# A hybrid encoder layer on eight cores: each weight chunk of the feed-forward part as two 512 KB transfers

**Profile.** The page is one execution under the profiler, slowest core; times in us unless marked ns, Lnnn a source line. Parts: engine busy times, 40 slices in busy tenths (PEclk is TensorE's granted clock), DMA queues, the critical chain, the costliest instruction groups (busy, mean ns, idle before and its releaser), DMA issues.

```text
span 706.5 us, 8470 instructions; the slowest of 8 cores (700.9 to 706.5 us)
## 1 busy us (share of the span) xinstructions
PE 672.8 (95%) x3008; PEld 453.8 (64%) x3008; DVE 587.5 (83%) x850; ACT 554.1 (78%) x878; POOL 0.2 (0%) x4
## 2 busy tenths in 40 slices
PE   9998999999999999999989999999999888889887
PEld 5776777777778887655556666566665545445543
DVE  3668679998977655689989999999998888888986
ACT  4863958888777555679999999999997878778874
POOL 0000000000000000000000000000000000000000
PEclk9999999999999999999999999999999999999999
DMA  8995675555744699999999999999999999999993
GB/s 231 323 325 186 221 247 187 173 186 182 228 138 169 210 329 321 312 332 335 346 348 335 341 332 346 342 338 336 341 344 343 339 334 340 342 339 330 346 337 110
DMA packets 29383, 203.91 MB, mean 289 GB/s; under 512 B 3419, under 2 KB 3419, under 8 KB 5467
## 3 DMA queue, kind: packets, MB, share of 16 engines
q1 hardware_dynamic: 29341, 203.37, 85.7%
HBM read 202.83 MB, written 0.52 MB: 288 GB/s over the span
## 4 chain that ended last, share of the span: by engine, by line
PE 45%; DMA 28%; DVE 17%; ACT 6%; issue 2%; SPq 1%; ACTq 0%; DVEq 0%
DMA w_raw<-w_up_dram 19%; DVE w_low L789 13%; PE acc L1096 9%; PE acc L1098 8%; PE acc L1097 8%; DMA w_raw<-w_in_dram 5%; DMA w_raw<-w_down_dram 5%; PE side L1096 4%; PE side L1098 4%; PE side L1097 4%; ACT w_high L502 4%; PE acc L1323 2%; DVE up_conv L935 1%; ACT up_conv L502 1%; ACT up_middle_tap L502 1%
## 5 line engine op out<-in xcount | busy, mean ns | idle before, releaser
L789 DVE TENSOR_TENSOR w_low<-w_raw,w_high 128x1024 fp32r<-128x1024 f32 x374 | 439.7, 1219 | 83.8 <-ACT w_high L502 81.5
L502 ACT ACTIVATE w_high<-w_raw 128x1024 fp32r<-128x1024 f32 (+1 forms) x378 | 383.8, 1056 | 91.7 <-PE acc L1098 37.8
L1096 PE MATMUL side<-w_high,h_high 128*66 128x512 f32 (+1 forms) x448 | 178.5, 398 | 10.2 <-DVE w_low L789 10.1
L1097 PE MATMUL side<-w_low,h_high 128*66 128x512 f32 (+1 forms) x448 | 176.2, 393 | 0.0
L1098 PE MATMUL side<-w_high,h_low 128*66 128x512 f32 (+1 forms) x448 | 175.9, 393 | 0.0
L1096 PEld LDWEIGHTS side<-w_high,h_high 128*66 128x66 f32 (+1 forms) x448 | 62.7, 140 | 59.7 <-DVE w_low L789 25.1
L1096 PE MATMUL acc<-w_high,h_high 128*128 128x512 f32 x240 | 95.0, 396 | 3.3 <-DVE w_low L789 3.3
L1098 PE MATMUL acc<-w_high,h_low 128*128 128x512 f32 x240 | 94.3, 393 | 0.0
L1097 PE MATMUL acc<-w_low,h_high 128*128 128x512 f32 x240 | 94.2, 393 | 0.0
L1098 PEld LDWEIGHTS side<-w_high,h_low 128*66 128x66 f32 (+1 forms) x448 | 62.7, 140 | 40.9
L1323 PE MATMUL acc<-w_high,hidden_parts 128*128 128x512 f32 x176 | 73.8, 420 | 12.3 <-DVE w_low L789 12.2
(11 more groups left out here) (144 smaller groups left out, 506.6 us busy)
## 6 DMA issues: line engine op xcount, KB each, us to landing
w_raw<-w_up_dram SPq DMA_DIRECT2D x88, 1024.0 KB, 28.4
w_raw<-w_down_dram SPq DMA_DIRECT2D x43, 1024.0 KB, 31.8
w_raw<-w_in_dram SPq DMA_DIRECT2D x39, 1024.0 KB, 6.6
w_raw<-w_out_dram SPq DMA_DIRECT2D x16, 1024.0 KB, 11.3
x_first<-x_t_dram SPq DMA_DIRECT2D x4, 512.0 KB, 10.5
x_raw<-x_t_dram SPq DMA_DIRECT2D x4, 512.0 KB, 21.3
w_raw<-w_in_dram SPq DMA_DIRECT2D x2, 512.0 KB, 9.2
w_raw<-w_down_dram SPq DMA_DIRECT2D x2, 512.0 KB, 30.6
```

What stands on the lines that cost most here:

```text
L502: return nc.scalar.activation(*args, **kwargs)
L789: v.tensor_tensor(w_low[:, u % SPLITS, :], raw(u // 2)[:, HALF * half:HALF * (half + 1)], w_high[:, u % SPLITS, :].bitcast(F32), ALU.subtr ...
L1096: mm(bank, high(j), wh, start=first and j == 0, stop=False)
L1097: mm(bank, high(j), wl, start=False, stop=False)
```

**Timings so far.**

| what | before |
|---|---|
| median of 3 runs | 709.42 us (708.22 to 709.55) |
| the profiled execution: time / span of its slowest core | 708.29 us / 706.5 us |
| spans of the eight cores | 700.9 to 706.5 us |
| TensorE matmul, VectorE, ScalarE busy | 95%, 83%, 78% of the span |
| DMA, mean over the span | 289 GB/s |
| chain that ended last | PE 45%, DMA 28%, DVE 17%, ACT 6% |
| ScalarE's waits for w_up and w_down chunks, 300 to 700 us | 18.9 us in 22, 11.7 us in 15 |
| w_up, w_down: 1 MB loads, median from issue to landing | 28.4 us, 31.8 us |

**Reference program.**

```python
def conv_ffn(h, w_up, ffn_dw_w, ffn_dw_b, w_down):
    u = h @ w_up                                  # 2048 -> 2 * 5632
    u = depthwise_conv_seq(u, ffn_dw_w, ffn_dw_b) # 3 taps over the rows
    g = u[..., :FFN_DIM]
    val = u[..., FFN_DIM:]
    return (jax.nn.silu(g) * val) @ w_down        # 5632 -> 2048

def reference(x, norm1_g, w_in, ...):             # x: 1 x 512 x 2048, float32
    h = rmsnorm(x, norm1_g)
    u = h @ w_in                                  # 2048 -> 5120
    a_out = conformer_conv_group(u[..., :2 * CONV_CH], ...)
    b_out = dilated_attention_group(u[..., 2 * CONV_CH:], q_norm_g, k_norm_g)
    x = x + jnp.concatenate([a_out, b_out], axis=-1) @ w_out
    h2 = rmsnorm(x, norm2_g)
    return x + conv_ffn(h2, w_up, ffn_dw_w, ffn_dw_b, w_down)
```

**Change tried.** Every chunk of the feed-forward part (not only the last chunk) is loaded by two transfers, one for each half of its columns: 128 rows of 4 KB each. The first half counts up a new semaphore of the slot, `half_arrived`, the second the slot's `w_arrived`. ScalarE waits for the first ahead of the chunk's first unit, and for the second ahead of its second unit. The condition on which SyncE fetches into a slot stays as it was, and so do the chunks ahead of the feed-forward part.

```diff
-        last_in, tables_ready, zeros_ready = (sem(n) for n in ("last_in", "tables_ready", "zeros_ready"))
+        half_arrived = [sem(f"half_arrived{k}") for k in range(SLOTS)]
+        halves_before = [sum(slots[b][0] == slots[c][0] for b in range(C_FFN, c)) for c in range(CHUNKS)]
+        tables_ready, zeros_ready = (sem(n) for n in ("tables_ready", "zeros_ready"))
...
-                elif c == CHUNKS - 1:
-
-                    sp.dma_start(raw(c)[:, 0:HALF], w[kg, n][:, 0:HALF]).then_inc(last_in, 16)
+                elif c >= C_FFN:
+
+                    sp.dma_start(raw(c)[:, 0:HALF], w[kg, n][:, 0:HALF]).then_inc(half_arrived[slot], 16)
                     sp.dma_start(raw(c)[:, HALF:], w[kg, n][:, HALF:]).then_inc(w_arrived[slot], 16)
                 else:
                     sp.dma_start(raw(c)[:], w[kg, n]).then_inc(w_arrived[slot], 16)
...
-                if u == UNITS - 2:
-                    act.wait_ge(last_in, 16)
-                elif half == 0 or c == CHUNKS - 1:
+                if c >= C_FFN and half == 0:
+                    act.wait_ge(half_arrived[slots[c][0]], 16 * (halves_before[c] + 1))
+                elif half == 0 or c >= C_FFN:
                     act.wait_ge(w_arrived[slots[c][0]], arrivals(c))
```

**Outcome.** Slower: a run takes 2.2% more time than it did.

The changed kernel takes 725.15 us (median of 4 runs) for 709.48 us before: a ratio of 1.0223, 95% interval 1.0187 to 1.026. On a second chip, against before on that chip (710.98 us), it took 730.63 us, a ratio of 1.0269 (1.0249 to 1.0289). So it is slower by 16 to 20 us. The profiled execution took 723.62 us, with spans of 712.6 to 721.9 us.

The account below looks back on a forecast made before the run. The prediction took the feed-forward part to be bound by the rate of incoming weights (339 to 340 GB/s). Early start 0, issue hidden, completion packets +4 us: 709.4 + 4 gave 713.5 us, range 703 to 732 us.

Parts of the forecast that it names:

- The stream of bytes sets the pace: Feed-forward part from 400 us on: DMA engines always busy at 339 to 340 GB/s, 132 chunks taking about 407 us.
- The earlier start of the first half is worth nothing at the end: ScalarE may start each feed-forward chunk about 1.5 us sooner, which is lead, not time, and worth 0 at the end.
- Small packets flow as fast: Feed-forward chunks: 4 KB packets flow as fast as 8 KB ones, trusting the kernel's end (371 GB/s) over its start.
- The completions: 16 added completion packets per feed-forward chunk, estimated at 0.03 us, 1% of a chunk: +4 us over 132 chunks.
- The issue is hidden: One more SyncE issue per feed-forward chunk costs nothing, since transfers wait in the queue long before they land.
- The slow rival: Start's rate, about 280 GB/s, as the rule: 0.66 us more per chunk, kernel nearly 800 us; one chance in twenty.

**Why the prediction had the direction and not the size.**

The main cause of the measured outcome is the rate at which the weights flow. The kernel before moved 340 GB/s through the feed-forward part, with the DMA engines fully busy, and the changed one, with 4 KB packets and two transfers per chunk, 324 to 334 depending on core and chip. The change cost 15.7 us on one chip (725.15 for 709.48 us) and 19.6 us on another (730.63 for 710.98 us). The 132 chunks are 138.4 MB: 407 us at 340 GB/s, 421 us at the 329 of the slowest core on the first chip, 427 us at the 324 of the slowest on the second, so 14 and 20 us. Of the steady stream alone, up to the last ten chunks, the traces show 13 and 18 us; another 4 and 5 us were lost over the last ten chunks, where the 16 DMA engines finished further apart than before, and a good microsecond came back behind them. By what was changed the loss has two parts:

- **The packet size, 12 us.** With one transfer per chunk as before, but 4 KB packets, the kernel took 1.0165 times as long, on both chips where it was run (720.45 for 708.68 us, 722.69 for 710.98 us). With 2 KB packets it took 1.0396 times as long (737.49 us). The median packet took 309 ns for 8 KB, 159 for 4 KB and 84 for 2 KB, which is 9 ns for each packet and 75 ns for each 2 KB. Eight packets more per engine and chunk are 8 x 9 x 132 = 9.5 us, and 24 more are 28.5 us; measured were 11.8 and 28.8 us. In the first of these the last ten chunks alone took 36.2 us for 33.0.
- **The second transfer of a chunk, 7 to 9 us on the chip where all were run.** There the change took 1.0269 times as long as the kernel before and one transfer with the same 4 KB packets 1.0165, 7.4 us less, and a second transfer of 1 KB per chunk, added to the kernel before, cost 8.8 us by itself (1.0124). On the chip of the first comparison the change took 1.0223, which leaves only 4 us for it beside the packets. By what mechanism was not shown.

The steps of the prediction, one by one:

- **"The stream of bytes sets the pace" held.** The DMA share stayed at 0.99 to 1.00 in every stretch from 300 to 690 us, and the lower rate makes up most of the time lost.
- **"The earlier start of the first half is worth nothing at the end" held as far as the runs can tell.** With ScalarE waiting for both halves again, the changed kernel took 726.62 us, 1.0263 of before (1.0225 to 1.0301), for 1.0223 and 1.0269 with the early start. A few us either way would not show in this; in the traces the stretch behind the last weights was about 1 us shorter with the early start.
- **"Small packets flow as fast" failed.** This is the step that went wrong, and it made the sum too small. The prediction read 371 GB/s at a share of 0.90 from 690 to 692 us on the slowest core and took that for the rate of 4 KB packets. In those 2 us a fifth of the bytes still came in 8 KB packets, and six of the seven other cores were at DMA shares of 0.00 to 0.41. The slowest core's packets hardly stalled any more, which hid the packet's own cost; that the other cores' traffic makes the stalls is likely from this, but no run tested it. The packet records of before show it: on core 7 the last 256 packets of 4 KB took 160 ns in the mean, while 1,280 of the same size at the start took 240 ns, yet the median was 159 ns in both. Compared by median with the 309 ns of an 8 KB packet, the kernel before held the 9 ns per packet already.
- **The completions were sized at 0.03 us per chunk, 4 us in all, from no row.** A completion packet took 9 ns, 1.2 us over 132 chunks. The whole second transfer cost 7.4 us on one chip, so it was the transfer, and not its completions, that had to be priced. The measured 15.7 us stand against a predicted 4, and the direction was partly luck: the sum came out slower through this term alone, with nothing in it for the packets, which made up 12 us.
- **"The issue is hidden" is doubtful.** Pieces of SyncE's issues (0.49, 1.31 and 1.04 us) stand in the late chain after the change and none before it, and a second transfer of nearly no bytes cost 8.8 us. No run separated the issue from the rest of a transfer's cost.
- **The slow rival, the start's 280 GB/s and nearly 800 us, did not come true.** The start is slow by stalls (240 ns in the mean against a median of 159), and the stalls of the steady part were about as long per byte with either packet size: 384.8 - 309 = 76 ns for 8 KB, and 2 x (198.6 - 159) = 79 ns.

The number of bytes under way was a further suspect, because landing fell from about 30 us to 19. With 1 MB transfers held to six under way, landing was 18.3 us, the rate 339 GB/s and the time 709.94 us, 1.0015 of before. It is not the cause. What this kernel's trace shows besides is how an issue of SyncE depends on the queue: 0.33 us in the median with six under way, 2.4 us in the kernel before, which had about ten under way (31 us from issue to landing, at 3.1 us for each chunk). So SyncE is not free of the queue, and what it would cost the stream was not tested.

On the packet's own cost, the Trainium skill, "DMA: Bandwidth & Descriptors", section "Why small descriptors are slow (HBM only)", says that each packet has a fixed overhead of about 3 cycles beside one cycle per 32 B. By that, two packets of 4 KB take 262 cycles for the 259 of one of 8 KB, an estimate of 1.2% from that page. The trace agrees in kind and not in size, and it decides: 318 for 309 ns, 2.9%. The same page's section "Bandwidth" has the rule to batch transfers to 1 MiB and more, beside figures for transfers that GpSimd issues; for the transfers here, issued by SyncE, the runs agree with it, since halving 1 MB transfers at equal packet size cost 7.4 us.

**What to carry to other kernels.**

Where the DMA engines are busy all the time, cutting a transfer in two is not free: price the added packets (here 9 ns each per engine) and the added transfer (here 30 to 70 ns per chunk, 4 to 9 us over 132 chunks) against what the earlier start gives, which is nothing while the stream itself is the limit. Read a packet's own cost from the median of its size and its stalls from mean less median; a rate from the start or the end of a kernel mixes the two, and here the end flattered. Look at the last chunks by themselves as well: a quarter of the loss here lay in the last ten of 132, where the mean rate of the stream does not show it.

**What was not expected of the hardware.**

- Packet times are sharp: medians of 309, 159 and 84 ns for 8, 4 and 2 KB on all eight cores, with a completion at 9 ns, and on top stalls of some 23% to 26% of the median.
- A second transfer of 16 rows of 64 bytes per chunk cost 8.8 us over 131 chunks, though its packets take 20 ns each time, 2.6 us. The share of the engines fell from 1.00 to 0.98, which cost every core 5 to 6 us; the rest fell on the core whose last ten chunks took 41.2 us for 33.0.
- With two 512 KB transfers per chunk the cores' rates spread from 324 to 332 GB/s; with one transfer of the same packets they lay at 330 and 331.
